# Front of a decoder-block kernel: each further token chunk loaded whole into buffers of its own, one chunk ahead

## The edit

For every further own chunk, and for the first chunk of earlier tokens, `issue` puts all eight loads into the queue ahead of the query heads of the present chunk. They go to the three stage slots and to further slots (`xst`, as many as fit) in the space of the buffers KT, Vg and PT, which are not in use yet. `prep` then only squares, scales and sums from these slots. With chunk 0 its steps are woven into query heads 6 and 7 alone, with later chunks into the middle of the eight heads. The weights of V and of the first key heads are issued with chunk 1, behind the sixth load of the next chunk. In PLAN eight tokens go from rank 3 to rank 2.

```diff
--- before.py
+++ after.py
@@ -30,8 +30,8 @@
 PLAN = [
     (0, [B3, B3, [48, 128, 128, 128]], []),
     (1200, [B3, B3, [36, 128, 128]], [B3, [48, 128, 128], [128, 128], [128, 128]]),
-    (2260, [[72, 128, 128, 128], B4], [B4, B4, B4, [84, 128, 128], B3]),
-    (3228, [[116, 128, 128], B4], [B4, B4, B4, B4, [28, 128, 128], B4, B3]),
+    (2260, [[80, 128, 128, 128], B4], [B4, B4, B4, [84, 128, 128], B3]),
+    (3236, [[108, 128, 128], B4], [B4, B4, B4, B4, [36, 128, 128], B4, B3]),
 ]
 RANKS = (0, 1, 2, 3)
 NOUT = max(sum(sum(b) for b in p[1]) for p in PLAN)
@@ -341,6 +341,7 @@
     KT = M("KT", [128, NKT, TMAX], BF16)
     Vg = M("Vg", [128, 3, NBLK, 4, 129], BF16)
     PT = M("PT", [128, NPT, 384], BF16)
+    QT_at = M.off
     QT = M("QT", [128, H, n], BF16)
     if npre:
         tok = M("tok", [128, 2, D], BF16)
@@ -356,7 +357,7 @@
     if npre:
         stage = M("stage", [128, NSTG, 2 * STG], F32)
     else:
-        M.off += NTMP * 4 * max(W)
+        M.off += (NTMP * 4 * max(W) + 31) // 32 * 32
     NSQ = 4 if npre and rank != 1 else 3
     sq = M("sq", [128, NSQ, max(WMAX, 128 * max(len(b) for b in own))], BF16)
     vb_at = M.off
@@ -433,7 +434,7 @@
               wvd[ch][:, q * 2048:(q + 1) * 2048].rearrange("p (k m) -> p k m", k=4), reads=behind, writes=[("wv", ch, q)])
 
 
-    def prep(region, off, hl, T, full=None, behind=()):
+    def prep(region, off, hl, T, full=None, slots=None):
 
         TT = hl + T
         out = []
@@ -441,10 +442,12 @@
         def load(kp):
             if off == 0:
                 sl, sk = front.slots[kp], ("head", kp)
+            elif slots:
+                sl, sk = slots[kp]
             else:
                 si, sk = stg_r.next()
                 sl = stage[:, si, :]
-                S.dma("sp", sl[:, :2 * TT], xs[:, off + kp * 2 * TT:off + (kp + 1) * 2 * TT], reads=behind, writes=[sk])
+                S.dma("sp", sl[:, :2 * TT], xs[:, off + kp * 2 * TT:off + (kp + 1) * 2 * TT], writes=[sk])
             for k in range(2):
                 kc = kp * 2 + k
                 src = sl[:, k * TT:(k + 1) * TT]
@@ -560,7 +563,7 @@
             c = g - npre
             return prep(c, xoff[c], halo[c], W[c]) if c else prep_own0()
         if g == 0:
-            return prep(nown, poff[0], 0, P0, (3, -1))
+            assert False
         if g == 1:
             return prep(REG[1], poff[1], 0, sum(pre[1]), (3, -2))
         base = prep(REG[g], poff[g], 0, sum(pre[g]))
@@ -935,23 +938,51 @@
     HK = [("head", i) for i in range(KC // 2)]
     SUMB = lambda i: 3 if (nown - i) % 2 == 0 else 2
     clk.merge(prep(0, xoff[0], halo[0], W[0], (SUMB(0), 0)))
-    S.inherit([("QT", h) for h in range(H)] + [("tok", i) for i in range(2)], HK)
+    FT = max(W[1:] + ([P0] if npre else []))
+    NX = (QT_at - front.end) // (FT * 8)
+    XK = [("xst", i) for i in range(NX)]
+    S.inherit([("QT", h) for h in range(H)] + [("tok", i) for i in range(2)] + XK, HK)
+    FS = [(stage[:, i, :], ("stg", i)) for i in range(NSTG)]
+    FS += [(M.at(front.end + i * FT * 8, "xst", [128, 2 * FT], F32), XK[i]) for i in range(NX)]
+    assert len(FS) >= KC // 2
+    fs_n = [0]
+
+    def issue(off, T, behind=()):
+        out = []
+        for kp in range(KC // 2):
+            sl, sk = FS[fs_n[0] % len(FS)]
+            fs_n[0] += 1
+            S.dma("sp", sl[:, :2 * T], xs[:, off + kp * 2 * T:off + (kp + 1) * 2 * T], reads=behind, writes=[sk])
+            out.append((sl, sk))
+        return out
+
     A0K = [("xg", nown, kc) for kc in range(KC)] + ["prow"] if npre else [("stg", i) for i in range(NSTG)]
     A0K += [("scr", i) for i in range(2)]
+    HOLD = lambda w: [(w, 0.0, lambda: None)]
     for c in range(nown):
+        slots, nxt = None, []
         if c + 1 < nown:
-            nxt = prep(c + 1, xoff[c + 1], 0, W[c + 1], (SUMB(c + 1), c + 1), [front.wqk[6]] if c == 0 else ())
-        else:
-            nxt = prep_stream(0)
-        if c == nown - 2:
-            behind = [("xg", c + 1, KC - 1)]
-            nxt += [(0, 0.0, lambda q=q: load_v(0, q, behind)) for q in range(4)] + [(0, 0.0, lambda h=h: load_head(h)) for h in range(4)]
-        if nxt:
-            nxt.append((3, 0.0, lambda: None))
+            slots = issue(xoff[c + 1], W[c + 1], [front.wqk[6]] if c == 0 else ())
+            nxt = prep(c + 1, xoff[c + 1], 0, W[c + 1], (SUMB(c + 1), c + 1), slots)
+        elif npre:
+            slots = issue(poff[0], P0)
+            nxt = prep(nown, poff[0], 0, P0, (3, -1), slots)
+        if c == 1:
+            behind = [slots[5][1]] if slots else ()
+            for q in range(4):
+                load_v(0, q, behind)
+            for h in range(4):
+                load_head(h)
         then = [None] * H
         if c == nown - 1:
             then = [lambda h=h: load_head(4 + h) for h in range(4)] + [lambda q=q: load_v(1, q) for q in range(4)]
-        clk.merge([x for h in range(H) for x in q_item(h, c, then[h])], nxt)
+        qs = [q_item(h, c, then[h]) for h in range(H)]
+        if c == 0:
+            clk.merge([x for q in qs[:6] for x in q])
+            clk.merge([x for q in qs[6:] for x in q], nxt + HOLD(1))
+        else:
+            clk.merge([x for q in qs for x in q], HOLD(2) + nxt + HOLD(3) if nxt else [])
+    S.inherit([("KT", i) for i in range(NKT)] + [("V", i) for i in range(3)] + [("pt", i) for i in range(NPT)] + ["Vg1"], XK)
     S.inherit([("KT", i) for i in range(NKT)] + [("V", i) for i in range(3)] + [("pt", i) for i in range(NPT)] + ["Vg1"], HK)
     dve(lambda e: e.memset(Vg[:, :, :, :, 128:129], 1.0), w=["Vg1"])
     dve(lambda e: e.memset(PT[:], 0.0), w=[("pt", i) for i in range(NPT)])
```

## The computation

```python
xn = rms_norm(h, norm_mix)                      # h: (2, 4112, 2048)
q, k, v, fg, cb, cc, cx, gl = split(xn @ w_in)  # 1024, 1024, 1024, 8, 3 x 1024, 4096
a = forgetting_attention(rms_norm(q), rms_norm(k), v, log_sigmoid(fg + b)) @ w_attn_out
c = (cb * short_conv(cc * cx, conv_w)) @ w_conv_out          # causal, width 3
g = sigmoid(gl + b_gate)
h = h + (g[0] * a + g[1] * c) @ w_o
h = h + square(relu(rms_norm(h, norm_mlp) @ w_up)) @ w_down  # 2048 -> 8192 -> 2048
```

## The kernel as it stood

| quantity | before |
|---|---|
| PE busy (matmuls) | 2078.9 us, 95% |
| DVE / ACT busy | 717.4 us, 33% / 669.6 us, 31% |
| chain of waits, PE's share | 90% |
| PE busy in 28 to 56 us, cores 4 / 5 / 6 / 7 | 6.67 / 4.46 / 5.24 / 2.33 us |
| PE busy in 56 to 165 us (109 us), cores 4 / 5 / 6 / 7 | 101.16 / 85.80 / 96.80 / 94.70 us |
| core 7, 28 to 56 us: DMA share, rate | 1.01, 184 GB/s |
| core 7, 56 to 82 us | 0.47, 141 GB/s |
| core 7, 110 to 140 us | 1.03, 214 GB/s |
| core 5, 56 to 82 us | 0.35, 96 GB/s |
| core 5, 110 to 165 us | 1.03, 185 to 207 GB/s |

### Its profile

The page is one execution under the profiler, slowest core; times in us unless marked ns, Lnnn a source line. Parts: engine busy times, 40 slices in busy tenths (PEclk is TensorE's granted clock), DMA queues, the critical chain, the costliest instruction groups (busy, mean ns, idle before and its releaser), DMA issues.

```text
span 2181.1 us, 35710 instructions; the slowest of 8 cores (2149.7 to 2181.1 us)
## 1 busy us (share of the span) xinstructions
PE 2078.9 (95%) x12977; PEld 1122.5 (51%) x12977; DVE 717.4 (33%) x1485; ACT 669.6 (31%) x1344; POOL 138.2 (6%) x263
## 2 busy tenths in 40 slices
PE   1889999999999999999999999999999999999999
PEld 0444555556456655555555555455555555555554
DVE  1444434334444534644333333322222222222222
ACT  1422777678567656400111111211011001100200
POOL 1100000000000000000000001000000000000000
PEclk8999999999999999999999999999999999999999
DMA  8791322133111122354444447655555555455573
GB/s 177 167 200 49 88 59 68 34 72 92 47 45 55 40 42 47 64 90 80 87 87 87 88 87 161 148 87 88 87 87 88 90 90 91 80 96 87 88 142 99
DMA packets 59567, 194.02 MB, mean 89 GB/s; under 512 B 6868, under 2 KB 11092, under 8 KB 59376
## 3 DMA queue, kind: packets, MB, share of 16 engines
q0 software_dynamic: 37200, 134.91, 36.8%
q1 hardware_dynamic: 22176, 56.62, 8.4%
HBM read 319.15 MB, written 7.24 MB: 150 GB/s over the span
## 4 chain that ended last, share of the span: by engine, by line
PE 90%; DMA 3%; DVE 3%; issue 2%; ACT 2%; SPq 0%; POOL 0%; DVEq 0%; ACTq 0%; POOLq 0%
PE pb L596 27%; PE pb L1246 18%; PE pb L1264 18%; PE pb L1167 4%; PE pb L1169 4%; PE pb L888 4%; PE pb L1207 4%; PE pb L866 4%; PE pb L1173 2%; PE pb L1171 2%; DMA stage_r<-xs 1%; DMA wv_f<-wqk 1%; ACT PT_r L876 1%; DMA head_f<-xs 1%; PE pb L759 1%
## 5 line engine op out<-in xcount | busy, mean ns | idle before, releaser
L876 ACT ACTIVATE PT_r<-pb,small_f 128x128 bf16<-128x128 f32 (+7 forms) x800 | 425.0, 570 | 185.9 <-PE pb L866 160.1
L1264 PE MATMUL pb<-mT_r,wring_r 128*128 128x372 bf16 (+1 forms) x2048 | 382.9, 349 | 0.0
L1246 PE MATMUL pb<-xg_r,wring_r 128*128 128x372 bf16 (+1 forms) x2048 | 382.9, 350 | 0.0
L1246 PEld LDWEIGHTS pb<-xg_r,wring_r 128*128 128x128 bf16 x2048 | 200.4, 98 | 181.7
L1264 PEld LDWEIGHTS pb<-mT_r,wring_r 128*128 128x128 bf16 x2048 | 199.3, 97 | 183.0
L596 PE MATMUL pb<-xg_r,wk_f 128*128 128x512 bf16 (+3 forms) x1152 | 265.9, 356 | 0.0
L1254 ACT ACTIVATE mT_r<-tmp_r 128x372 bf16<-128x372 f32 (+1 forms) x128 | 73.3, 572 | 594.2 <-DVE tmp_r L1251 594.1
L596 PE MATMUL pb<-wv_f,xg_r 128*128 128x512 bf16 x928 | 241.6, 383 | 0.0
L888 PE MATMUL pb<-Vg_r,PT_r 128*128 128x129 bf16 (+1 forms) x1680 | 201.2, 221 | 11.2 <-DVE acc_r L905 5.8
L152 POOL DMA_DIRECT2D wring_r<-wst x216 | 114.1, 531 | 1450.8 <-PE pb L1246 350.8
L866 PE MATMUL pb<-QT_r,KT_r 128*128 128x128 bf16 (+3 forms) x800 | 192.7, 278 | 12.4 <-ACT PT_r L876 10.4
(11 more groups left out here) (128 smaller groups left out, 1442.7 us busy)
## 6 DMA issues: line engine op xcount, KB each, us to landing
wring_r<-wst POOLq DMA_DIRECT2D x216, 512.0 KB, 5.5
stage_r<-xs SPq DMA_DIRECT2D x56, 512.0 KB, 4.0
tok_r<-xr POOLq DMA_DIRECT2D x17, 512.0 KB, 5.2
wk_f<-wqk POOLq DMA_DIRECT2D x12, 512.0 KB, 27.4
wv_f<-wv POOLq DMA_DIRECT2D x8, 512.0 KB, 19.1
res_r<-xs SPq DMA_DIRECT2D x16, 256.0 KB, 5.3
yT<-h_r SPq DMA_DIRECT2D x16, 256.0 KB, 4.2
head_f<-xs SPq DMA_DIRECT2D x8, 472.0 KB, 13.0
```

The source lines that it names most:

```text
L876: act(lambda e: e.activation(out=PT[:bt, pi, 0:Wq], in_=sb[:bt, 0:Wq], func=AF.Exp, bias=bias, scale=rnk2[par][:bt, j * 8 + h:j * 8 + h + ...
L1246: ins = e.matmul(pb[bank][:, :Wt], lhsT=wu[:, kc, :], rhs=xg[t][:, kc, hl:hl + Wt], start=(kc == 0), stop=(kc == KC - 1))
L1264: ins = e.matmul(pb[bank][:, :Wt], lhsT=wd[:, kc, :], rhs=uT[:, kc, TSL[t]], start=(kc == 0), stop=(kc == KC - 1))
```

## Forecast, written ahead of the run

PE was taken to bound the kernel nearly everywhere except the front. Front gains and 12 us for moved tokens put core 7 at 2181 - 18 - 12 = 2151 and core 5 at 2152; forecast 2158 us, 2142 to 2174 eight times in ten.

## On the chip

The kernel now needs 1.4% less time.

The kernel after took 2154.78 us in the median of four runs (2152.88 to 2157.4). The ratio to the kernel before is 0.9862, with a 95% interval of 0.9838 to 0.9886: 1.4% faster, about 28 us. (Some runs of a kernel take up to 17% longer, among them the one of 2521.5 us before; every ratio and every mean span in this text leaves them out.) The profiled execution took 2154.35 us.

What follows compares the result with a forecast made beforehand.

Steps and rivals of the forecast that it cites:

- The price of the tokens: All products of own tokens but K and V: eight moved tokens take 12 us off rank 3 and onto rank 2.
- the front alone: The new front without the moved tokens: it would have left core 7 at 2163 us.
- The step that failed: Front, chunk 0: six query heads run as their weights land, about 17 us in all, fitting before 50 us.
- the foreseen 12 us: Front of core 7: PE idles some 12 us until chunk 1 has landed, beside 10 us filled by heads and sums.
- The terms that were mis-sized: Net gains at the front: 18 us on core 7, 25 on core 5, 15 on core 6, 10 on core 4.
- the pressure of the K and V weights: Behind the front, these weights press on the DMA, already full from 110 us; no separate size given.
- The transfer of chunk 1: Front: 4.2 MB issued at 49 us take about 20 us at 214 GB/s.
- the 70 us of the forecast: Front of core 7: the sums of chunk 1 end near 70 us.
- The other side: Chunk 1 lands fully under the heads, PE never waits again, every rank gains about 40 us: 2138 us; chance 0.09.

## Looking back

### Why the prediction's time was right, and which of its steps failed

**The time.** 2158 us was forecast, with 2142 to 2174 us, and 2154.78 us was measured; the forecast gain of 28 us is what the comparison shows, 1.4%. The main cause: PE was idle at the front of every core, and the change fills two different holes. Before, a sum of chunk 1 stood in PE's program order behind the first 12 matmuls of chunk 0's query heads and ahead of all the others, and waited 25.67 us for its load. Behind chunk 0, further chunks came through three slots and PE waited again: from 80 to 200 us core 5's PE waited 19.3 us for sums before, and 4.5 us after. With only the order of chunk 0's heads changed, and the tokens moved, the kernel took 2181.5 us (ratio 0.9987); with only the rest of the change to the front (slots, early loads and what goes with them), and the tokens moved, 2172.0 us (0.9938); with both, 2154.8 us (0.9862). With the tokens moved and neither, 2182.8 us (0.9992).

**Why neither alone is enough.** With the heads in front but the ring of three slots, chunk 0's heads end 10.5 us earlier on core 7 than with the tokens alone moved. But the DMA engines are half idle from 56 to 80 us (share 0.51, 155 GB/s), and rank 1, which loads two further chunks of its own and then one of earlier tokens, stayed at 2172.7 us. With all loads issued at once but the sums still woven among the heads, PE waited 26.14 us again, chunk 0's heads ended where they did before, and rank 2 stayed at 2166.2 us; rank 1, which gains behind chunk 0, fell by 21.1 us. The Trainium skill, in "TensorE: Matmul & The Clock Gate", section "Step-by-step: what each phase is for", says that TensorE's queue may pull weight loads forward, while the matmuls themselves keep their program order. The trace agrees: no head's matmul passed the waiting sum in 26 us.

**The price of the tokens.** Eight own tokens were priced at 12 us from the MLP's row. Moved alone they took 12.9 us off rank 3 and put 14.8 us on rank 2; the MLP's row itself moved by 3.4 us on each, which is 12 us over all products. That the front alone would leave core 7 at 2163 us was a little too high: with the new front and the old division rank 3 took 2158.5 us on average, and the kernel 2161.1 us, 6 us more than with the tokens moved.

**The step that failed.** The prediction let six heads run on their weights before 50 us and put an idle time of some 12 us behind them, until chunk 1 had landed. The trace shows only four heads before 42 us, and the idle time in front of the fifth (head 4), 10.7 us on core 7, and not for its weights or for chunk 1. The first write of QT waited for the last head's weights through an inherited dependency, and so the four banks of the query heads stayed full. The prediction had no such wait. With that one dependency taken out head 4 started at 42.8 us instead of 51.9 us. The sum held in part by luck: the unforeseen 10.7 us stood in place of the foreseen 12 us. Without the dependency chunk 0's heads ended 3.4 us earlier on core 7, since 5.9 of the 9.3 us came back as waits for sums, and 5.5 to 8.9 us earlier on the other three cores looked at. Whether the kernel is faster for it stays open: 2151.6 us in the median, with a ratio whose interval, 0.9825 to 0.9938, holds that of the kernel after.

**The terms that were mis-sized.** The front was forecast to give ranks 0 to 3 10, 25, 15 and 18 us; with the tokens held equal it gave 15.0, 30.8, 18.6 and 18.2 us. The order of the ranks is right but for ranks 2 and 3, which gained the same, and three of four are too small by 4 to 6 us. For rank 1 the missing part is likely the pressure of the K and V weights on the DMA engines, for which the forecast took something off. The engines are full indeed (share 1.02 on core 5 from 80 to 140 us), but PE is busy 55.0 of these 60 us, where it was busy 47.7 us before, and 17.0 of core 5's gain came behind chunk 0. No run varied that pressure alone. For rank 0 it explains little, as 13.7 us were gained on core 4 by the end of chunk 0's heads already: there the gain from the order was set too low. The errors did no harm to the time, again with some luck: rank 3, whose 18 us were right, sets the end together with rank 2, where 3.6 us more gain met 2.8 us more for the tokens.

The transfer of chunk 1, set to 20 us at 214 GB/s, was set too slow. With x in the queues core 7 moved 337 GB/s from 54 to 66 us, and the loads issued from 48.8 us on had all landed by 67.6 us (none took over 12.9 us). That gained little, since the sums still ended at 72.5 us, near the 70 us of the forecast: the vector engine, which squares and scales what has landed, was busy all 4.00 us from 62 to 66 us.

**The other side.** A gain of 40 us on every rank, with PE never waiting again, didn't come. PE still waited 24 us on core 7 between 20 and 200 us for two things alone: 10.7 us before head 4, 12.9 us before sums.

### What to carry to other kernels

When every core has its own share of the work, price a change for each and take the largest: here the kernel gained 0.1% from the moved tokens alone (within the noise), 0.1% with the new order as well, 0.6% with the new loading instead, and 1.4% with all three. Each time but the last, a rank that had gained little was left to set the end. An instruction that waits in an in-order queue costs what stands behind it, so look at what is ready and put that first; then make the loads behind it independent of the consumers' pace. And where a scheduler derives waits from recorded reads, a read that was recorded only to order a transfer becomes a reader of that buffer for all who inherit it: follow a surprising releaser back to the code.

### What the runs showed of the hardware that was not expected

The rate of the DMA engines differed by what was loaded. With the share near 1, core 7 moved 337 GB/s from 54 to 66 us, while it loaded x as float32 into float32 slots, and 172 to 174 GB/s while it loaded weights from float32 into bf16 (42 to 50 us):

```profile
42.00:46.00 4.00, 0.00 (x0) 0.00 (x0) 0.00 (x0) 0.00 (x0) 0.00 (x0) 0.82 1.05 172
46.00:50.00 4.00, 0.00 (x0) 0.00 (x0) 0.00 (x0) 0.00 (x0) 0.00 (x0) 0.50 1.02 174
...
54.00:58.00 4.00, 4.00 (x25) 2.46 (x24) 0.60 (x1) 1.34 (x3) 0.00 (x0) 0.90 1.01 329
58.00:62.00 4.00, 3.47 (x21) 1.76 (x20) 2.26 (x5) 3.25 (x8) 0.00 (x0) 1.00 1.01 315
62.00:66.00 4.00, 2.49 (x13) 0.90 (x10) 4.00 (x9) 2.26 (x5) 0.00 (x0) 1.00 1.02 367
```

In this table of windows the columns are the busy time of PE, its weight loads, DVE, ACT and POOL, then the granted clock, the DMA share and GB/s. The ratio of two fits a limit on the bytes read, 2 x 174 = 348 GB/s; that is an argument, no run varied it. What the page of the profile counts speaks for it: before, on core 7, the queue that loads the weights moved 134.91 MB and the queue of x 56.62 MB, of which the 7.24 MB written to HBM are a part. Twice the first and the rest of the second are 319.2 MB, and 319.15 MB were read from HBM.

The same rows show the granted clock fall from 0.82 to 0.50 while PE stood idle (from 41.2 to 51.9 us). What that costs is seen in the timeline: after the wait the first 12 matmuls of a head took 3.40 us (at 51.93 us), those at 38.30 us, of the same shape, 2.01 us. From 58 to 62 us the granted clock was 1.00 again, which is the level of 2.4 GHz; 0.50 is that of 1.2 GHz. Here a filled wait would therefore have given back a little more than its length, 1.4 us in this head.
